# Expert items of two widths: sorting experts by token count on the chip

## What was changed

The expert items get two widths. Item 0 stays expert 0, with 96 slots. DVE sorts the other seven by token count, and the written-out items 0 to 6 have, in turn, 96, 64, 96, 64, 96, 64 and 96 slots; items from 7 on, in the loop, have 96. The order of experts is: expert 0, the third smallest of the others, the largest, the second smallest, the second largest, the smallest, the third largest, and the one left over. `posx` now has six offsets (0, 64, 96, 160, 192, 256), of which a narrow expert uses 0, 64, 160, 256 and a wide one 0, 96, 192; an expert with more tokens than its width gets further items of 96 slots at the end of the table, as before. Which expert an item has is now known only on the chip, so SP reads its code from the table for every item but item 0 and addresses all their tiles by a register. The places of item 0 do not depend on the table and are made before it. PE, ACT and DVE read `n_items` just before the loop. All functions that build an item take its number of groups of 32, `nt`, and leave out the matmuls, transposes and copies of the third group where it is 2. The six counts of `yn_sb` per item become one, at the last copy.

The diff, cut to its core:

```diff
+ITEM_TILES = (3, 2, 3, 2, 3, 2, 3, 3)
+OFFSETS = (0, 64, 96, 160, 192, 256)
+NR = len(OFFSETS)
@@ SP
+            def chosen(i):
+                return sp.value_load(items[0:1, i:i + 1] if isinstance(i, int) else items[0:1, bass.ds(i, 1)],
+                                     min_val=0, max_val=NR * NE - 1)
+            sp.wait_ge(table_ready, 1)
             for i in range(1, LOOP0):
+                e = sp.snap(chosen(i) % NE, min_val=0, max_val=NE - 1)
                 for j in range(EXPERT_TILES):
-                    expert_tile(i, j, [w[0, i] for w in (w_moe_gate, w_moe_up, w_moe_down)])
-            sp.wait_ge(table_ready, 1)
+                    expert_tile(i, j, [dyn(w, e) for w in (w_moe_gate, w_moe_up, w_moe_down)])
...
@@ PE
-            pe.wait_ge(table_ready, 1)
-            count = pe.value_load(n_items[0:1, 0:1], min_val=NE, max_val=MAXI)
             pe.wait_ge(P_ready, 1)
-            gather()
+            gather(ITEM_TILES[0])
...
-                    for n in range(4 * NT):
+                    for n in range(4 * nt):
...
-                for f in range(2):
+                for f in range(2 * (nt - 2)):
                     last = tr(banks[:, 6 + g % 2, 256 + 64 * f:256 + 64 * (f + 1)],
...
             for i in range(LOOP0):
-                item(i, i == 0)
+                item(i, i == 0, ITEM_TILES[i], ITEM_TILES[i - 1], ITEM_TILES[i + 1])
+            pe.wait_ge(table_ready, 1)
+            count = pe.value_load(n_items[0:1, 0:1], min_val=NE, max_val=MAXI)
             with pe.Fori(LOOP0, count) as i:
-                item(i, False)
+                item(i, False, NT, NT, NT)
@@ ACT
-                    fn(msg[0:64, g % 2], banks[64:128, g % 2, :], ACT.Silu).then_inc(msilu, 1)
+                    fn(msg[0:64, g % 2, 0:256 * (nt - 1)], banks[64:128, g % 2, 0:256 * (nt - 1)], ACT.Silu).then_inc(msilu, 1)
...
+                if nt == 3:
+                    for h in range(4):
+                        q = (h + 2) % 4
+                        last = nc.scalar.copy(ynat[64:96, 256 * h:256 * (h + 1)], banks[CT * q:CT * (q + 1), 5, 0:256])
+                last.then_inc(yn_sb, 1)
@@ DVE
+            places(0, ITEM_TILES[0])
+            cnt, key, rank, turn8 = (ovr[0:1, 8 * n:8 * n + 8] for n in range(4))
...
+            step(stt(key, cnt, float(NE), K("key_add", 1), ALU.mult, ALU.add))
...
+            step(V.max(rank, key))
...
+            step(V.tensor_copy(pair[:, :, 0], rank[:, 0:4]))
+            step(V.tensor_copy(pair[:, 0:3, 1], rank[:, 5:8]))
+            step(V.tensor_copy(turn8[:, 7:8], rank[:, 4:5]))
...
+            step(tt(same, bc(turn8, 2, NE), bc(key, 1, NE), ALU.is_equal))
...
+            step(red(items_f[0:1, 0:NE], same, AX, ALU.add))
...
```

## The program it belongs to

```python
logits = (h @ w_router).astype(jnp.float32)          # 264 x 8
top_v, top_i = lax.top_k(logits, TOP_K)              # 2 of 8
wts = jax.nn.softmax(top_v, axis=-1)
gate = jnp.sum(jax.nn.one_hot(top_i, N_EXPERTS) * wts[..., None], axis=-2)
for e in range(N_EXPERTS):
    acc = acc + gate[..., e, None] * swiglu(h, wg[e], wu[e], wd[e])
# swiglu(h, wg, wu, wd) = (silu(h @ wg) * (h @ wu)) @ wd;  wg, wu: 1024 x 3584, wd: 3584 x 1024
```

## Baseline

| | |
|---|---|
| runs | 1679.02 us (median of 3) |
| the profiled execution | 1678.98 us, its span 1677.1 us |
| PE busy | 1637.5 us (98% of the span) |
| DVE, ACT busy | 336.2 us (20%), 234.0 us (14%) |
| DMA | 471.8 MB, 281 GB/s in the mean |
| granted clock of PE | 0.99 in the mean |
| expert stage | 655 to 1651 us, eight items |

### Profiler output for the unedited kernel

How to read it: one execution, slowest core, us unless ns; L and a number is a source line. 1 busy time by engine, 2 the same in 40 slices (tenths; PEclk the granted TensorE clock), 3 DMA queues, 4 the chain that set the end, 5 groups by cost and what they waited for, 6 DMA issues and landing times.

```text
span 1677.1 us, 44351 instructions
## 1 busy us (share of the span) xinstructions
PE 1637.5 (98%) x20349; PEld 1102.2 (66%) x20349; DVE 336.2 (20%) x795; ACT 234.0 (14%) x566; POOL 12.6 (1%) x26
## 2 busy tenths in 40 slices
PE   6999999999999999999999999999999999999998
PEld 4887877878865676556556556556556556556555
DVE  5112222131357922001001001001001001001002
ACT  2000000010235611011001001001001001101102
POOL 1000000000000000000000000000000000000000
PEclk9999999999999998999999999999999999999999
DMA  9476666544345681999999999999999998998960
GB/s 347 169 291 236 226 225 226 200 156 133 114 141 169 135 329 55 353 385 340 344 385 339 340 389 339 340 389 339 340 388 340 340 388 331 349 387 322 358 247 27
DMA packets 212219, 471.80 MB, mean 281 GB/s; under 512 B 9306, under 2 KB 35082, under 8 KB 211769
## 3 DMA queue, kind: packets, MB, share of 16 engines
q1 hardware_dynamic: 211105, 466.79, 76.2%
q0 software_dynamic: 928, 2.18, 0.4%
HBM read 466.14 MB, written 11.63 MB: 285 GB/s over the span
## 4 chain that ended last, share of the span: by engine, by line
PE 91%; DMA 3%; DVE 3%; ACT 1%; issue 1%; SPq 1%; DVEq 0%; ACTq 0%
PE banks L1051 35%; PE banks L1084 17%; PE banks L657 9%; PE banks L673 5%; PE banks L720 5%; PE banks L1009 3%; DMA arena<-in_cache_kv 3%; PE banks L972 2%; PE banks L801 1%; PE banks L1099 1%; PE banks L572 1%; PE banks L1062 1%; PE banks L921 1%; PE banks L638 1%; PE banks L1064 1%; PE banks L896 1%
## 5 line engine op out<-in xcount | busy, mean ns | idle before, releaser
L1051 PE MATMUL banks<-ring,arena 128*32 128x256 f32 x10752 | 592.6, 380 | 0.3
L1051 PEld LDWEIGHTS banks<-ring,arena 128*32 128x32 f32 x10752 | 344.5, 110 | 228.1 <-issue 1.9
L1084 PE MATMUL banks<-ring,arena 128*32 128x256 f32 x5376 | 300.5, 379 | 0.0
L1084 PEld LDWEIGHTS banks<-ring,arena 128*32 128x32 f32 x5376 | 173.7, 110 | 115.1
L657 PE MATMUL banks<-hT,ring 128*128 128x264 f32 x896 | 202.5, 387 | 0.6 <-DVE hT L1313 0.6
L657 PEld LDWEIGHTS banks<-hT,ring 128*128 128x128 f32 x896 | 169.2, 190 | 38.2 <-issue 5.5
L1756 DVE TENSOR_TENSOR arena<-arena,banks 64x256 f32<-64x256 f32 x56 | 23.8, 424 | 824.7 <-ACT arena L1280 824.7
L673 PE MATMUL banks<-arena,ring 128*128 128x264 f32 x448 | 101.4, 387 | 0.0
L1279 ACT ACTIVATE arena<-banks 64x256 f32<-64x256 f32 x56 | 21.1, 376 | 549.9 <-PE banks L1051 549.9
L673 PEld LDWEIGHTS banks<-arena,ring 128*128 128x128 f32 x448 | 84.6, 190 | 19.2 <-issue 5.0
L1270 ACT COPY arena<-banks 128x384 f32<-128x384 f32 x56 | 26.8, 479 | 260.9 <-PE banks L1064 260.9
(11 more groups left out here) (273 smaller groups left out, 959.7 us busy)
## 6 DMA issues: line engine op xcount, KB each, us to landing
ring<-in_w_moe_gate SPq DMA_DIRECT2D x56, 2048.0 KB, 14.4
ring<-in_w_moe_up SPq DMA_DIRECT2D x56, 2048.0 KB, 9.1
ring<-in_w_moe_down SPq DMA_DIRECT2D x56, 2048.0 KB, 13.8
arena<-in_cache_kv SPq DMA_DIRECT2D x64, 256.0 KB, 7.6
ring<-in_cache_kv SPq DMA_DIRECT2D x128, 128.0 KB, 2.4
ring<-in_w_ffn_gate SPq DMA_DIRECT2D x7, 2048.0 KB, 12.7
ring<-in_w_ffn_up SPq DMA_DIRECT2D x7, 2048.0 KB, 12.4
ring<-in_w_ffn_down SPq DMA_DIRECT2D x7, 2048.0 KB, 14.2
```

What stands on the lines that cost most here:

```text
L1051: last = mm(banks[rows, 2 * kind + g % 2, at], xe[:, c, CT * t:CT * (t + 1)], (wg, wu)[kind][:, c, 256 * h:256 * (h + 1)], start=(c == 0 a ...
L1084: last = mm(banks[CT * q:CT * (q + 1), 4 + place // 2, 256 * (place % 2):256 * (place % 2 + 1)], hidden(g, s, t), w[:, s, 256 * h:256 * (h ...
```

## Measured

The edit saved 3.8% of the run time.

The changed kernel takes 1617.44 us in the median of four runs (1613.07 to 1620.27); the kernel before, run beside it, 1679.72 us. The ratio is 0.9624 (0.9597 to 0.9651): 62 us less, where 79 were forecast. The profiled execution took 1617.19 us, its span 1615.4.

What follows compares the result with a forecast made beforehand. TensorE was taken to bound every item, with weight loads a tenth behind. 1678.98 - 75.5 (pairs) - 3.4 (first lead) - 0.9 (item 0) + 0.5 (count read) + 0.5 (clock) was written as 1599.2, stated as 1600 us; range 1580 to 1622.

Steps and rivals of the forecast that it cites:

- TensorE bounds, loads come second: Expert stage: TensorE needs 124.6 us per item, its 21 tiles 112.0; a narrow item alone takes TensorE 86.1.
- A pair costs its 42 tiles: Each narrow and wide item together: 224.0 us of loads against 249.2 before; three pairs give 75.5 us.
- Registers, table, moved reads cost nothing: Register addresses nothing, table hidden on DVE, 0.9 us gained before item 0, 0.5 lost at item 7's count read.
- Rival A: Expert stage: TensorE stays the bound because loads can run faster; 1564 us, or 1582 at the lower tile price; 6%.
- B: Weight loads run slower without their rests: 1640 us at 371 GB/s, 1679 at 354 GB/s; 8%.
- D: Expert items: a narrow expert with over 64 tokens adds another wide item, 1725 us; 2%.
- Rival C: Narrow cycles: each wait leaves TensorE at half speed for the rest of the cycle, 1822 us; 3%.
- the clock ... so I take 0.5 in all: Waits in narrow cycles cost clock; only what reaches into wide items counts, 0 to 10 us, taken as 0.5.
- the gather for a narrow item has fewer columns ...; I count it at nothing: Gather of a narrow item: at most a third of its 5.53 us saved, counted as nothing.
- The tile price: Load time per weight tile: 5.43 us for gate or up, 5.14 for down, 112.0 for an item's 21.
- A pair therefore never gives the loads a rest: Narrow items fall 25.9 us behind the loads, wide ones gain 12.6, so a pair costs its tiles, 224.0 us.
- the first pair's lead from a full ring: First pair: about three tiles, 16.0 us, lie ahead while a wide item refills 12.6; 3.4 us gained once.

Runs made afterwards that it cites:

- experiment 4: Changed kernel, but each weight tile of the three narrow items loaded by half (wrong weights), matmuls unchanged: 1576.80 us, ratio 0.9388.
- experiment 1: Changed kernel, but gather, copies and places for a narrow item have 96 columns again: 1609.38 us, ratio 0.9584.
- experiments 5 and 6: Changed kernel with fixed weight addresses and no table reads for items 1 to 6: 1618.54 us; changed kernel with 96 slots for every item: 1676.48 us.
- the two fillers: TensorE does matmuls on constants where it waited for tiles: on the changed kernel 1615.69 us, with 96-column gathers as well 1611.71 us.
- experiment 7: Changed kernel with 96-column gathers and the order wide, narrow, wide, wide, narrow, wide, narrow, wide: 1607.65 us, ratio 0.9565.

## Looking back

### Why the prediction held, and where it was short

The mechanism was right. *TensorE bounds, loads come second*: a narrow item alone was put at 86.1 us and is 86.0 without its loads (experiment 4); with them it takes 95 to 102. *A pair costs its 42 tiles*: over the train the loads are busy nearly all the time, and three pairs take 676.9 us with the clock kept at the gathers (experiment 1). At the train's mean of 391 GB/s a tile is 2.097 / 0.391 = 5.36 us, 126 of them 675.8. *Registers, table, moved reads cost nothing*: experiments 5 and 6 show no cost. Item 0's gather follows its filler without the 0.95 us of the earlier trace rows, and no gap shows at the count's late read, where I had put 0.5. *Rival A* fell with the waits for tiles, *B* with 391 GB/s, *D* with 56 gate tiles. *Rival C* fell for the place that it named, the narrow cycles: their lost clock, 10.3 us in three items, is covered by the loads, as the two fillers show. The Trainium skill (TensorE: Matmul & The Clock Gate, HAM oscillation) has a kernel whose TensorE goes cold at each DMA wait. The trace agrees that waits cost clock, with 0.93 in item 3, the item with the longest waits; in the narrow items here this costs no time.

The sum of the forecast has a slip: its terms give 1600.2 and not 1599.2, and the 1600 that I said stands.

Two terms were mis-sized, and they make nearly all of the 17 us between 1600 and 1617.4. First the step "the clock ... so I take 0.5 in all", which looked for lost clock at waits alone. Another of my steps, "the gather for a narrow item has fewer columns ...; I count it at nothing", is where it arose: the gather is no faster with 64 columns and drops the clock to half. Taking that away gave 8.0 us. I had put the gather in an item that waits for weights, but it stands at the end of the wide item before, where PE waits for no tile and nothing covers it: item 0 ends later, and a wide item that is slow lets the ring fill and the loads rest, as at 1238 to 1262 us, 315 GB/s at a share of 0.88.

Then the pairs: 676.9 us with that mended, where I had 3 x 224.0 - 3.4 = 668.6. The tile price was right, and the step that failed is "A pair therefore never gives the loads a rest". Windows of the first experiment, its train cut where the loads run freely and where they rest, and the start of item 1 ahead of it:
```profile
780.00:800.00 20.00, 19.53 (x303) 12.09 (x298) 5.55 (x17) 3.86 (x10) 0.00 (x0) 1.00 0.91 332
...
830.00:1010.00 180.00, 172.04 (x2804) 104.00 (x2800) 15.40 (x36) 19.04 (x42) 0.00 (x0) 0.96 1.04 393
1010.00:1030.00 20.00, 19.53 (x300) 11.88 (x291) 5.87 (x18) 2.26 (x6) 0.00 (x0) 1.00 0.99 365
1030.00:1150.00 120.00, 109.69 (x1709) 63.48 (x1705) 11.16 (x29) 10.57 (x25) 0.00 (x0) 0.91 1.04 394
...
1230.00:1260.00 30.00, 29.53 (x484) 17.93 (x480) 5.96 (x18) 4.87 (x12) 0.00 (x0) 1.00 0.99 369
1260.00:1430.00 170.00, 162.20 (x2709) 95.54 (x2705) 15.48 (x37) 16.37 (x37) 0.00 (x0) 0.97 1.04 394
```
The 393 that I had made of the two rates of the earlier trace rows holds over 120 to 180 us, and the train's 391 is a mean with rests in it, above all at the start of the narrow items. Over the three pairs the mean is 389; at 393 the same bytes would take about 670 us, so by this estimate the rests are some 7 of the 8.3 us. The last one or so is the first pair's lead from a full ring, which came out smaller than my 3.4; experiment 7 didn't clearly show that lead either. Why the ring is full again at the second and third narrow item stays open. By my count a wide item refills 12.6 of the 16.0 us that the ring holds ahead; items 2 and 4 also lost 3.4 us of clock each behind their scatters, which would make up the difference, but no run of this order kept their clock. 8.0 + 8.3 are 16.3 of the 17.4; the last microsecond is within the scatter of the runs.

### What to carry to other kernels

When two resources stand within a tenth of each other, work taken from the first is worth what the second has in idle time, and that can be read before: the DMA share and rate at the boundaries, item by item. A tile price comes from a stretch with a queue behind it, and the rests of the loads are a term of their own: a mean over 600 us, with a few rests in it, was half a percent under the price. Work made narrower may not become shorter, and where its engine has a clock to lose it can become longer: look at the granted clock of the narrowed instructions themselves, not only behind idles.

### What was not expected of the hardware

The granted clock fell from full to half without an idle. At each of the three 64-column gathers of the changed kernel PE was then doing, or had just done, 48 matmuls of 88 rows and 64 columns back to back; in the same places with 96 columns (experiment 1) it stayed at 1.00. Over all runs a 64-column gather in which it fell took 7.2 to 8.2 us, one in which it fell only behind it 5.57 to 5.59, and a 96-column one 5.50 to 5.60.

An issue on SP takes long where the loads set the pace. The timeline of SP after shows it:
```profile
853.25 1.88 SPq L499 DMA_DIRECT2D ring<-in_w_moe_gate  x1
855.23 10.29 SPq L499 DMA_DIRECT2D ring<-in_w_moe_up  x1
865.71 5.04 SPq L499 DMA_DIRECT2D ring<-in_w_moe_gate  x1
```
An issue that takes 0.37 us elsewhere (before, in the median) becomes one of up to 10. SP has nothing else to do here, and the loads go on at 394 GB/s from 850 to 880 us. What such an issue would cost on an engine that also computes, no run here shows.
